# Norm factors of the delta rule's queries and keys: spread over partitions by DMA instead of by one-hot products

## What was changed

The one-hot products and their PSUM banks go. In their place ScalarE's DMA queue copies a row of `ss` to all 128 partitions of a buffer; three buffers that are free by then (the two padded input buffers of the convolution, and its result) are used in turn, in waves of three, three and two heads, issued behind gab, behind lk and behind the first half of lv. VectorE multiplies a whole head (512 or 768 tokens) by its buffer, in waves behind lq, behind lk and behind lv. `ss` moves to another place, so that the last projection's output doesn't lie over it.

```diff
-    k.ss = k.sb("ss", [8, LT], R0 + 105 * K)
+    k.ss = k.sb("ss", [8, LT], R0 + 117 * K + 384)
...
+    k.spread = [k.pad[0], k.pad[1], k.cvr]
...
-def scale_pe(k, pe, m):
-    for t0, n in ((0, L), (L, LC))[0:1 if m < 4 else 2]:
-        ps = room(k, pe, ("qkn", m, t0), AB5)
...
-        pe.matmul(ps[:, 0:n], k.ident[0:8, m:m + 1].to_broadcast([8, 128]), k.ss[:, t0:t0 + n], start=True,
-                  stop=True).then_inc(*k.ev.put("pe_late", ("mm", "qkn", m, t0)))
...
+WAVES = (("lq", (0, 1, 2)), ("lk", (3, 4, 5)), ("lv", (6, 7)))
...
+def scale_act(k, act, ms):
+
+    for m in ms:
...
+        if m >= 3:
+            act.wait_ge(*k.ev.at(("scaled", m - 3)))
+        n = qk_len(m)
+        act.dma_start(k.spread[m % 3][:, 0:n], k.ss[m:m + 1, 0:n].unsqueeze(1).to_broadcast([1, 128, n])).then_inc(
+            *k.ev.put(f"d_spread{m % 3}", ("spread", m), n=16))
...
+def scale_dve(k, dve, ms):
+    for m in ms:
+        dst = qk_of(k, m)[:, 0:qk_len(m)]
+        dve.wait_ge(*k.ev.at(("spread", m)))
+        dve.scalar_tensor_tensor(dst, dst, 128.0 ** -0.5 if m < 4 else 1.0, k.spread[m % 3][:, 0:qk_len(m)], ALU.mult,
+                                 ALU.mult).then_inc(*k.ev.put("dve_qkn", ("scaled", m)))
...
@@ proj_pe
-        if m in (9, 11):
-            scale_pe(k, pe, (m - 9) // 2)
...
-    for m in range(2, 8):
-        scale_pe(k, pe, m)
...
@@ proj_act
             if st == "gab":
                 vt_act(k, act, 11)
+                scale_act(k, act, WAVES[0][1])
             if ends:
                 next_hi(k, act, key)
+        if st == "lk":
+            scale_act(k, act, WAVES[1][1])
...
         next_hi(k, act, key)
+        if i == 0:
+            scale_act(k, act, WAVES[2][1])
...
@@ proj_dve
-        if m in (9, 11):
-            scale_dve(k, dve, (m - 9) // 2)
...
-    for m in range(2, 8):
-        scale_dve(k, dve, m)
...
+        if st == "lq":
+            scale_dve(k, dve, WAVES[0][1])
+    scale_dve(k, dve, WAVES[1][1])
     for i, key in enumerate(keys_of("lv", 512)):
         steps()
         next_lo(k, dve, key)
+    scale_dve(k, dve, WAVES[2][1])
+    dve.wait_ge(*k.ev.at(("scaled", 7)))
     mod_sum_dve(k, dve, MODS_PROJ - 1)
     plain_dve(k, dve, "llr", 0, 32)
```

More of the change, by code:

```diff
@@ L1115, in proj_mem @@
     k.llr = k.sb("llr", [32, LT], R0 + 105 * K)
-    k.ss = k.sb("ss", [8, LT], R0 + 105 * K)
+    k.ss = k.sb("ss", [8, LT], R0 + 117 * K + 384)
     k.pad = [k.sb("pad", [128, NPAD], R0 + 108 * K), k.sb("pad", [128, NPAD], R0 + 111 * K + 256)]
-    k.cvr = k.sb("cvr", [128, LT + 1], R0 + 114 * K + 512)
+    k.cvr = k.sb("cvr", [128, LT + 1], R0 + 114 * K + 320)
+    k.spread = [k.pad[0], k.pad[1], k.cvr]
 def qk_parts(m):
@@ L1149, in late_pe, with qk_len @@
             ins.then_inc(*k.ev.put("pe_late", ("mm", "vt", m, t0), *([("late", m)] if t0 else [])))
-def scale_pe(k, pe, m):
-    for t0, n in ((0, L), (L, LC))[0:1 if m < 4 else 2]:
-        ps = room(k, pe, ("qkn", m, t0), AB5)
-        if m == 0:
-            pe.wait_ge(*k.ev.at(("ss", 0)))
-            pe.wait_ge(*k.ev.at(("ss", L)))
-        pe.matmul(ps[:, 0:n], k.ident[0:8, m:m + 1].to_broadcast([8, 128]), k.ss[:, t0:t0 + n], start=True,
-                  stop=True).then_inc(*k.ev.put("pe_late", ("mm", "qkn", m, t0)))
[L1162 to L1168, removed]
+WAVES = (("lq", (0, 1, 2)), ("lk", (3, 4, 5)), ("lv", (6, 7)))
+def qk_len(m):
+    return L if m < 4 else LT
+def scale_act(k, act, ms):
+    for m in ms:
+        if m == 0:
+            act.wait_ge(*k.ev.at(("ss", 0)))
+            act.wait_ge(*k.ev.at(("ss", L)))
+            act.wait_ge(*k.ev.at(("late", 10)))
+            act.wait_ge(*k.ev.at(("late", 11)))
+        if m >= 3:
[9 more added lines that the diff above has]
+                                 ALU.mult).then_inc(*k.ev.put("dve_qkn", ("scaled", m)))
 def proj_pe(k, pe):
@@ L1328, in late_dve @@
         dve.wait_ge(*ev.at(("out", "vt", m, 4)))
-        dve.memset(buf[:, L + 1:L + 2], 0.0).then_inc(*ev.put("dve_proj", ("pad free", m)))
+        if m < 10:
+            dve.memset(buf[:, L + 1:L + 2], 0.0).then_inc(*ev.put("dve_proj", ("pad free", m)))
 def proj_dve(k, dve):
```

## The computation

```python
def l2norm(u):
    return u * lax.rsqrt(jnp.sum(u * u, axis=-1, keepdims=True) + EPS)
...
        gdn_q=l2norm(heads(gq, GDN_HEADS, GDN_DK)) * GDN_DK ** -0.5,
        gdn_k=l2norm(heads(gk, GDN_HEADS, GDN_DK)),
```

## Where the time went without the edit

| | |
|---|---|
| measured time | 3980.58 us |
| profiled execution, span | 3971.9 us |
| PE busy | 3876.2 us (98%) |
| VectorE (DVE) busy | 2080.0 us (52%) |
| ScalarE (ACT) busy | 1325.4 us (33%) |
| DMA, mean | 88 GB/s |

### Its profile

One profiled execution on the slowest core, in us unless ns is written; L12 is line 12 of the kernel. 1 busy time (PEld: TensorE's weight loads), 2 busy tenths in 40 slices (PEclk: granted clock), 3 DMA queues, 4 the chain that ended last, 5 costly groups with the idle time before them and its releaser, 6 DMA issues.

```text
span 3971.9 us, 47501 instructions
## 1 busy us (share of the span) xinstructions
PE 3876.2 (98%) x19522; PEld 3199.9 (81%) x19522; DVE 2080.0 (52%) x3073; ACT 1325.4 (33%) x1977; POOL 502.1 (13%) x526
## 2 busy tenths in 40 slices
PE   8999999999999989999999989999999999999999
PEld 5788988788878878888888867888888888778887
DVE  6636566646459985333443554443643344553345
ACT  3335444322233233223322354322432233342233
POOL 0025551100012220001100143000100000010001
PEclk9999999999999999999999999999999999999999
DMA  6220003545231114233232321232322233022322
GB/s 217 85 70 1 1 1 117 159 138 182 82 101 47 61 40 137 88 104 96 94 101 80 109 64 43 96 101 83 119 87 94 94 98 97 22 64 91 106 89 70
DMA packets 342866, 350.73 MB, mean 88 GB/s; under 512 B 9595, under 2 KB 338107, under 8 KB 342396
## 3 DMA queue, kind: packets, MB, share of 16 engines
q1 hardware_dynamic: 342652, 347.70, 27.4%
HBM read 345.31 MB, written 2.10 MB: 87 GB/s over the span
## 4 chain that ended last, share of the span: by engine, by line
PE 77%; DVE 8%; ACT 1%; issue 1%; POOL 0%; DVEq 0%; ACTq 0%
PE ps L378 22%; PE ps L380 22%; PE ps L379 22%; PE ps L1576 2%; DVE wlo L360 1%; PE ps L3616 1%; PE ps L3603 1%; PE ps L3586 1%; PE ps L385 1%; PE ps L3117 1%; PE ps L2945 1%; PE ps L466 0%; PE ps L465 0%; PE ps L467 0%; DVE uv L2807 0%
## 5 line engine op out<-in xcount | busy, mean ns | idle before, releaser
L360 DVE TENSOR_TENSOR wlo<-raw,whi 128x2048 fp32r<-128x2048 f32 (+6 forms) x305 | 622.0, 2040 | 880.3 <-ACT whi L354 880.2
L378 PE MATMUL ps<-Xh,whi 128*128 128x512 f32 x2632 | 1034.2, 393 | 5.2 <-ACT cr L2707 2.5
L380 PE MATMUL ps<-Xh,wlo 128*128 128x512 f32 x2632 | 1026.2, 390 | 0.0
L379 PE MATMUL ps<-Xl,whi 128*128 128x512 f32 x2632 | 1026.0, 390 | 0.0
L354 ACT ACTIVATE whi<-raw 128x2048 fp32r<-128x2048 f32 (+6 forms) x305 | 514.5, 1687 | 1074.0 <-PE ps L380 1066.3
L378 PEld LDWEIGHTS ps<-Xh,whi 128*128 128x128 f32 x2632 | 495.1, 188 | 116.7 <-issue 13.9
L380 PEld LDWEIGHTS ps<-Xh,wlo 128*128 128x128 f32 x2632 | 495.0, 188 | 104.3
L379 PEld LDWEIGHTS ps<-Xl,whi 128*128 128x128 f32 x2632 | 495.1, 188 | 103.6 <-issue 1.4
L378 PE MATMUL ps<-HDh,whi 128*128 128x512 f32 x1056 | 411.7, 390 | 0.0
L380 PE MATMUL ps<-HDh,wlo 128*128 128x512 f32 x1056 | 410.9, 389 | 0.0
L379 PE MATMUL ps<-HDl,whi 128*128 128x512 f32 x1056 | 410.8, 389 | 0.0
(11 more groups left out here) (585 smaller groups left out, 5606.2 us busy)
## 6 DMA issues: line engine op xcount, KB each, us to landing
raw<-in_ffn_w SPq DMA_DIRECT2D x44, 1024.0 KB, 5.4
raw<-in_ffa_w_gate_up SPq DMA_DIRECT2D x44, 1024.0 KB, 5.0
raw<-in_ffb_w_gate_up SPq DMA_DIRECT2D x44, 1024.0 KB, 5.1
mslot<-in_mod_w SPq DMA_DIRECT2D x28, 1024.0 KB, 8.0
raw<-in_mod_w SPq DMA_DIRECT2D x20, 1024.0 KB, 6.0
raw<-in_ab_w_in SPq DMA_DIRECT2D x14, 1024.0 KB, 5.2
raw<-in_ffn_w SPq DMA_DIRECT2D x16, 768.0 KB, 4.4
raw<-in_hy_w_in SPq DMA_DIRECT2D x12, 1024.0 KB, 5.2
```

What stands on the lines that cost most here:

```text
L360: dve.tensor_tensor(k.part(k.wlo, c), k.raw(c), k.part(k.whi, c).bitcast(F32), ALU.subtract).then_inc(*k.ev.put("dve_wlo", ("lo", n), ("ra ...
L378: pe.matmul(o, wh, xh, start=first, stop=False)
L379: pe.matmul(o, wh, xl, start=False, stop=False)
L380: return pe.matmul(o, wl, xh, start=False, stop=last)
```

## On the chip

The edit cost 0.53% of the run time.

The changed kernel takes 3996.81 us (median of seven runs, 3993.01 to 4011.66) against 3981.2 us before: a ratio of 1.0053 with a 95% interval of 1.004 to 1.0065, so it is slower by about half a per cent. Executions of one kernel lie some 20 us apart (the profiled one took 4010.69 us, span 4008.9 us), so totals are compared by medians and the steps of a stage inside one trace.

The account below looks back on a forecast made before the run. TensorE was taken to bound the kernel around the change: 15.7 us off its queue less 2.3 us given back in VectorE's tail, net 13.4 us, gives 3967 us, range 3963 to 3975.

Parts of the forecast that it names:

- Gain on TensorE: In TensorE's queue: removing one-hot products saves 1.1 and 12.3 us, and a gate projection at full clock 2.3 us; together 15.7 us.
- Two multiplications in VectorE's tail: After VectorE's last wait on TensorE: two multiplications over 768 columns, about 1.04 us each plus waits, give back 2.3 us.
- the sum: Whole kernel: 15.7 us off TensorE's queue less 2.3 us given back, net gain 13.4 us, so 3967 us.
- I take both as hidden: First two waves of row spreads: hidden behind a whole projection and inside VectorE's idle 11.45 us, so no cost.
- The third wave: In VectorE's tail before the delta rule's scan: not hidden, its two multiplications cost 2.3 us.
- The other side: 128 reads of one partition make a 1 MB wave take over 45 us, engines queue behind; about 3995 us; slower 0.05.

## Looking back

### Why the prediction was wrong

The main cause: every spread reads its row 128 times from one partition of SBUF, and such reads bring about 27 GB/s in all (27 GB/s, with six such spreads and nobody waiting for them, over 10 us in which nothing else moved and the DMA engines were busy for 88%). A key head of 384 KB then takes 12.5 to 14.8 us, the second wave of 1 MB 40 us (issued at 214.68, its last head multiplied at 254.85), and a packet holds a DMA engine for 1.09 us. With the same sizes, queue, places and waits but 128 source partitions a packet took 0.093 us and the kernel 3961.1 us instead of 3996.81; with a single row in HBM as the source 3960.01 us. The Trainium skill, in "SBUF — State Buffer", section "Door 1: The DMA port swizzle", says that DMA bandwidth goes by how many of 16 ports the partitions reach, at 27.2 GB/s a port; the changed kernel's trace agrees in size, with 27.6 GB/s between two heads (393,216 bytes in 14.27 us) and 26.7 to 31.4 over the four gaps between the last five. Whether the limit is the partition's own or that of a port which neighbours share was not tried.

Point by point:

- Gain on TensorE, predicted as 15.7 us (1.1 and 12.3 us of one-hot products, 2.3 us of a gate projection at half clock): right, if a little small. With no spreads at all VectorE's last long wait for TensorE in the projections ended 17.2 us earlier (240.02 instead of 257.19). In the changed kernel the gate projection starts 13.27 us earlier, and its first 12 products take 2.80 instead of 4.97 us, with the granted clock at 1.00 (2.4 GHz) where it had been 0.50 (1.2 GHz) behind the one-hot products.
- Two multiplications in VectorE's tail, predicted to give back 2.3 us: right. With no spreads at all the stretch from that wait's end to the end of the projections grew from 8.83 us (257.19 to 266.02) to 11.46 us (240.02 to 251.48), and the projections ended 14.5 us earlier, against 13.4 predicted. That kernel took 3960.09 us, below the 3967 that the sum gave and the 3963 at which the range began; the two profiled spans differ by 15.3 us, so the sum fits the traces better than the medians.
- "I take both as hidden", of the first two waves: the step that failed. It put no price on a spread, as if one landed like any other transfer (1 MB of weights takes 5 to 6 us in the kernel before). The second wave needed 40 us where VectorE had 11.45 us of idle time. VectorE did not wait for the first wave, but that wave was not hidden either: a weight chunk came late beside it, as the next point shows.
- The path of the loss was only half seen. The prediction looked only at VectorE's waits, but the spreads share the DMA engines with the weights. With six spreads running and nobody waiting for them the kernel already took 3979.38 us, 19.3 more than without any; with VectorE's waits for these six put back 3979.44. The late weights are the cost in both: the projections' chunks of 1 MB, which had landed in 5.2 us, took 13.3 to 13.4, and TensorE waited 6.1 us for one of them before the second wave was even issued. In the changed kernel itself VectorE's waits do reach TensorE: it stood for 11.7 us until VectorE had the last head of the second wave.
- The third wave, predicted at 2.3 us for its multiplications alone, cost 17 us more: with it left out the changed kernel took 3979.44 us instead of 3996.81. In VectorE's tail nothing can hide it: VectorE waits 4.24 and 11.55 us for its two heads, and 1.82 us for a weight chunk behind them, and TensorE is idle for 19.9 us before the scan. The tail took 29.60 us (260.93 to 290.53) against 11.46 without spreads.
- The other side was named, with its mechanism and nearly its time: 128 reads of one partition, a wave of over 45 us, a kernel of about 3995 us. Measured were 40 us and 3996.81. That the time fits so closely is in part luck, as neither the late weights nor the third wave's cost in the tail was in it. What was wrong is its chance of 5%: no row of the kernel before had a transfer that reads one partition many times, so nothing in the profile spoke for the ordinary rate that was taken as likely.

Gain and loss together, by medians: without spreads 3960.1 us; the first two waves add 19.3 us, and with nobody waiting for them they add as much; the third adds 17.4 us and gives the 3996.8. These are differences of the same medians, so that they add up proves nothing. Inside the traces, at VectorE's last step of the projections, the two parts are 13.9 us (251.48 to 265.33) and 25.2 us (to 290.53): which of the two is larger stays open.

### What to carry to other kernels

A copy of one SBUF row to all partitions by DMA ran at about 27 GB/s here, though its bytes, packets and destinations look like those of any wide copy: price it by its source, as bytes by that rate. These slow transfers also held the engines that the weights' queue uses, so look for late weight loads before looking for the wait on the transfer itself. If a row has to be spread by DMA, 128 reads of a row in HBM landed in 4 to 7 us here, without costing the kernel any time that the runs could show; the store of the row to HBM ahead of it was not tried.

### What had not been expected of the hardware

- The issue of a transfer can take long by itself. On ScalarE's queue the spreads' issues took up to 9.50 us for two, and ScalarE's next evacuation waited for them; the same issues with 128 source partitions took 0.47 to 0.87 us each:

```profile
176.90 6.77 ACTq L1171 DMA_DIRECT2D pad<-ss  x1
...
240.67 9.50 ACTq L1171 DMA_DIRECT2D pad<-ss  x2
250.22 1.49 ACT L1284 ACTIVATE lv<-ps 128x256 f32<-128x256 f32 x5 [9.14 <-issue]
```

- A small transfer suffers as much as a large one: the weight chunk of 128 KB took 24.9 us beside the spreads, and 2.4 us beside the same spreads from 128 partitions.
- A wait of TensorE cost more than its length, as the granted clock was low around its end. With six spreads and nobody waiting for them, TensorE waited 6.11 us, and the granted clock was 0.56 from 210 to 218.4 us. Without spreads it was 1.00 in that stretch. An estimate from these numbers: with TensorE busy for 7.05 us of the stretch, the low clock cost some 3 us more.
